# Cached keys stored feature by head by token in each page, and no key transposes in the sample group's scores

### What does this kernel compute?

```python
DEC_BATCH = 8; DEC_SEQ = 4; PAST_LEN = 512; PAGE_SIZE = 128; N_HEADS = 4; QK_HEAD = 128
# cache_k (DEPTH, N_PHYS, PAGE_SIZE, N_HEADS, QK_HEAD), float32
k_past = cache_k[l][page_table].reshape(dec_batch, past_len, N_HEADS, QK_HEAD)
v_past = cache_v[l][page_table].reshape(dec_batch, past_len, N_HEADS, VAL_DIM)
...
s = jnp.einsum('bqhcd,bkhcd->bhcqk', q, k, preferred_element_type=jnp.float32) * (HEAD_DIM ** -0.5)
s = s - slopes[None, :, None, None, None] * dist
s = jnp.where(dist >= 0.0, s, NEG_INF)
p = jax.nn.softmax(s, axis=-1)
a = p[:, :, 0] - lam * p[:, :, 1]
return jnp.einsum('bhqk,bkhe->bqhe', a.astype(v.dtype), v, preferred_element_type=jnp.float32)
```

### What does the change do?

The host hands the key cache over as page, feature, head, token instead of page, token, head, feature; the values keep their layout. A landed key page has a feature in each partition, and the score products read it in place, as four pieces of 128 tokens. The page transposes, the copies out of PSUM, the tiles `kt_s` and their semaphores are gone. The loads of keys 4 to 7 and of the first values wait for finished scores (`s_sss`) and no longer for finished transposes (`s_kp`). Two waits of the output product for the copies are gone as well.

```diff
--- before.py
+++ after.py
@@ -245,7 +245,6 @@
         state, pw = raw[:, 1, 0:512], raw[:, 1, 512:1024].rearrange("p (g n) -> p g n", g=4)
         d_t = [raw[:, 1, 1024:1568], raw[:, 2, 0:544]]
         page = raw[:, 0:4, :].rearrange("p s (a n) -> p (s a) n", a=4)
-        kt_s = [A(A_P, 4, 512), A(A_QT, 4, 512)]
         q_blk = [k_t[:, t, 0:512].rearrange("p (a n) -> p a n", a=16) for t in range(2)]
         pr = A(A_P, 4, 512)
         aa, at_sb = A(A_A, 2, 512), A(A_AT, 2, 512)
@@ -314,8 +313,7 @@
         s_oc, s_o2 = sem("o_reciprocals"), sem("o_squared")
         s_os, s_or, s_on, s_ot, s_oh_, s_ol = (sem(n) for n in ("o_squares", "o_root", "o_normed", "o_transposed", "o_hi", "o_lo"))
         s_pg = [sem(f"pages_loaded{i}") for i in range(4)]
-        s_qb, s_kp, s_sss = sem("q_blocks"), sem("page_groups_transposed"), sem("sample_score_groups")
-        s_kc, s_kd, s_vd = sem("page_t_out_on_scalar"), sem("page_t_out_on_vector"), sem("sample_values_done")
+        s_qb, s_sss, s_vd = sem("q_blocks"), sem("sample_score_groups"), sem("sample_values_done")
         s_smx, s_se, s_sa, s_ptr, s_pe = (sem(n) for n in ("sample_max", "sample_exp", "sample_weights", "sample_wt", "sample_wt_out"))
         s_xr, s_w, s_he = [sem(f"x_reloaded{i}") for i in range(3)], sem("w_out_unit"), sem("h_unit")
         s_h2a = sem("first_h2_stored")
@@ -467,12 +465,12 @@
                 if s == 3:
                     sp.wait_ge(s_ust, 32)
                 if s in (4, 8):
-                    sp.wait_ge(s_kp, s)
+                    sp.wait_ge(s_sss, s)
                 if s == 12:
                     sp.wait_ge(s_vd, 1)
                 for n in range(PAGES):
                     sp.dma_start(page[:, PAGES * (s % 4) + n, :],
-                                 a[cache][0][bass.ds(number[b * PAGES + n], 1)].rearrange("a t h d -> (a t) (h d)")).then_inc(s_pg[s % 4], 16)
+                                 a[cache][0][bass.ds(number[b * PAGES + n], 1)].rearrange("a p h n -> (a p) (h n)")).then_inc(s_pg[s % 4], 16)
 
             for b in range(NB):
                 load_pages("cache_k", b, b)
@@ -898,27 +896,11 @@
                 act_e.wait_ge(s_smx, t + 1)
                 act_e.activation(s_smp[:, t, :], s_smp[:, t, :], ACT.Exp, bias=st[:, 32 + t:33 + t], accum_out=st[:, 34 + t:35 + t]).then_inc(s_se, 1)
 
-            def page_t(g):
-
-                act_e.wait_ge(s_kp, g + 1)
-                if g == 1:
-                    act_e.wait_ge(s_qb, 2)
-                if g >= 2:
-                    act_e.wait_ge(s_sss, g - 1)
-                for b in range(2):
-                    act_e.activation(kt_s[g % 2][:, b, :], ps[:, b, :], ACT.Copy).then_inc(s_kc, 1)
-
-            page_t(0)
             o_square(3)
-            page_t(1)
             o_root(3, P)
-            page_t(2)
             o_scale(3)
-            page_t(3)
             o_hi(3)
             sample_exp(0)
-            for g in range(4, 8):
-                page_t(g)
             sample_exp(1)
             act_e.wait_ge(s_sss, 2 * H)
             start = Chunks(PRO, 0)
@@ -1221,22 +1203,9 @@
                 weights(i)
                 if i % 4 == 1 and i >= 9:
                     o_lo(i // 4 - 2)
-            def page_t(g):
-
-                v.wait_ge(s_kp, g + 1)
-                if g >= 2:
-                    v.wait_ge(s_sss, g - 1)
-                for b in range(2, 4):
-                    v.tensor_copy(kt_s[g % 2][:, b, :], ps[:, b, :]).then_inc(s_kd, 1)
-
             sample_queries()
             o_lo(2)
-            page_t(0)
-            page_t(1)
             o_recip(3)
-            page_t(2)
-            page_t(3)
-
 
             def sample_softmax(t):
                 v.wait_ge(s_sss, H * (t + 1))
@@ -1640,35 +1607,21 @@
                         last = pe.matmul(ps[:, 6 + qt % 2, P * h:P * h + P], at_sb[:, (i - 1) % 2, P * k:P * k + P], v_nat[:, k, P * h:P * h + P], start=k == 0, stop=k == qt)
                     last.then_inc(s_pv, 1)
 
-            def page_transposes(g):
+            def sample_scores(g):
 
                 t, h = g // H, g % H
                 if g == 0:
                     pe.wait_ge(s_sb, 16)
-                for b in range(4):
-                    if h == 0:
-                        pe.wait_ge(s_pg[b], 64 * (t + 1))
-                    if g >= 1:
-                        pe.wait_ge(s_kc if b < 2 else s_kd, 2 * g - 1 + b % 2)
-                    if g == 4 and b == 2:
-                        pe.wait_ge(s_he, 4)
-                    for k in range(PAGES):
-                        last = pe.transpose(ps[:, b, P * k:P * k + P], page[:, PAGES * b + k, P * h:P * h + P], ident)
-                last.then_inc(s_kp, 1)
-
-            def sample_scores(g):
-
-                t, h = g // H, g % H
-                if g == 0:
                     pe.wait_ge(s_ate, 16)
                     pe.wait_ge(s_qb, 2)
                 if g == 4:
                     pe.wait_ge(s_smx, 1)
                     pe.wait_ge(s_ol, 3)
-                pe.wait_ge(s_kc, 2 * g + 2)
-                pe.wait_ge(s_kd, 2 * g + 2)
+                if h == 0:
+                    for b in range(4):
+                        pe.wait_ge(s_pg[b], 64 * (t + 1))
                 for b in range(4):
-                    pe.matmul(ps[32 * b:32 * b + 32, B_SS + t, :], q_blk[t][:, H * b + h, :], kt_s[g % 2][:, b, :], start=h == 0, stop=h == H - 1,
+                    pe.matmul(ps[32 * b:32 * b + 32, B_SS + t, :], q_blk[t][:, H * b + h, :], page[:, PAGES * b:PAGES * b + PAGES, P * h:P * h + P], start=h == 0, stop=h == H - 1,
                               tile_position=(0, 32 * b))
                 for b in range(4):
                     last = pe.matmul(ps[32 * b:32 * b + 32, B_NEW, 32 * t:32 * t + 32], q_blk[t][:, H * b + h, :], k_t[:, h, 512:544],
@@ -1676,10 +1629,7 @@
                 last.then_inc(s_sss, 1)
 
             def sample_group(t):
-                page_transposes(4 * t)
                 for h in range(H):
-                    if h + 1 < H:
-                        page_transposes(4 * t + h + 1)
                     sample_scores(4 * t + h)
 
             def sample_transposes(t):
@@ -1714,8 +1664,6 @@
                     i = OUT_UNITS.index((t, c))
                     if t == 0:
                         pe.wait_ge(s_lo, 8 + c + 1)
-                    if i < 2 or 4 <= i < 6:
-                        pe.wait_ge(s_kd, 8 + 8 * (i // 4))
                     if i >= 2:
                         pe.wait_ge(s_he, i - 1)
                     w = [wv[0][(8 + c) % RING], wv[1][(8 + c) % RING]]
@@ -1911,6 +1859,7 @@
     from concourse.bass_utils import run_bass_kernel_spmd as run
 
     arrays = {n: np.ascontiguousarray(v) for n, v in inputs.items()}
+    arrays["cache_k"] = np.ascontiguousarray(arrays["cache_k"].transpose(0, 1, 4, 3, 2))
     arrays.update(constants())
     nc = bacc.Bacc("TRN2", target_bir_lowering=False, num_devices=1)
     program(nc, {n: (v.shape, v.dtype) for n, v in arrays.items()})
```

### Where does the old version spend its time?

One profiled execution on the slowest core, in us unless ns is written; L12 is line 12 of the kernel. 1 busy time (PEld: TensorE's weight loads), 2 busy tenths in 40 slices (PEclk: granted clock), 3 DMA queues, 4 the chain that ended last, 5 costly groups with the idle time before them and its releaser, 6 DMA issues.

```text
span 1391.2 us, 34927 instructions
## 1 busy us (share of the span) xinstructions
PE 1306.1 (94%) x15154; PEld 702.0 (50%) x15155; DVE 383.0 (28%) x634; ACT 269.6 (19%) x586; POOL 311.0 (22%) x319
## 2 busy tenths in 40 slices
PE   5999779997998999999999999999999999999993
PEld 5999547995343333333333444555444444444442
DVE  4322584256211112222211112212111111222112
ACT  5432584132010111111111111111110100110012
POOL 1100000102613322223232222222322222222212
PEclk9999889996999999999999999999999999999997
DMA  8523404666799999999999999999999999999975
GB/s 241 149 75 124 153 1 152 242 226 278 298 412 414 388 418 417 418 415 417 416 414 412 413 416 415 416 417 415 416 412 413 414 415 415 412 415 415 409 302 163
DMA packets 76231, 472.02 MB, mean 339 GB/s; under 512 B 14638, under 2 KB 36266, under 8 KB 51505
## 3 DMA queue, kind: packets, MB, share of 16 engines
q1 hardware_dynamic: 54121, 443.38, 78.0%
q0 software_dynamic: 22064, 27.99, 7.9%
HBM read 457.02 MB, written 21.81 MB: 344 GB/s over the span
## 4 chain that ended last, share of the span: by engine, by line
PE 67%; DMA 22%; DVE 4%; issue 2%; ACT 2%; POOL 2%; SPq 1%; POOLq 0%; ACTq 0%; DVEq 0%
PE ps L1812 32%; PE ps L1838 18%; PE ps L1530 11%; DMA raw<-w 8%; DMA freed<-w 8%; DMA sum_rows<-arena 2%; DMA sum_rows<-arena,idx_s 1%; PE ps L1656 1%; POOL slot_table L654 1%; PE ps L1706 1%; DVE arena L1181 1%; DMA raw<-w_in 1%; DVE stats L1185 1%; SPq L474 1%; DMA raw<-cache_v 1%
## 5 line engine op out<-in xcount | busy, mean ns | idle before, releaser
L1812 PE MATMUL ps<-freed,arena 128*32 128x512 f32 x2976 | 333.2, 595 | 5.7 <-DVE arena L1370 3.2
L1812 PE MATMUL ps<-raw,arena 128*32 128x512 f32 x2976 | 333.0, 594 | 1.1 <-DMA raw<-w 1.0
L1838 PE MATMUL ps<-freed,act_t 128*32 128x256 f32 x5952 | 327.3, 379 | 2.1 <-DMA freed<-w 2.1
L1838 PEld LDWEIGHTS ps<-freed,act_t 128*32 128x32 f32 x5952 | 212.4, 110 | 126.1 <-issue 23.0
L1410 DVE TENSOR_TENSOR arena<-ps,arena 128x512 f32<-128x512 f32 x64 | 58.3, 953 | 605.6 <-PE ps L1812 605.6
L1812 PEld LDWEIGHTS ps<-freed,arena 128*32 128x32 f32 x2976 | 103.5, 110 | 212.6 <-issue 199.4
L1812 PEld LDWEIGHTS ps<-raw,arena 128*32 128x32 f32 x2976 | 100.5, 110 | 216.5 <-issue 198.3
L636 POOL DMA_INDIRECT arena<-h_rows,idx_g x87 | 91.6, 1053 | 524.7 <-issue 523.7
L646 POOL DMA_INDIRECT sum_rows<-arena,idx_s x87 | 137.3, 1578 | 100.6 <-issue 98.1
L1530 PE MATMUL ps<-hi,t_hi 128*128 128x256 f32 x400 | 116.3, 291 | 3.5 <-ACT raw L807 2.1
L1530 PE MATMUL ps<-lo,t_hi 128*128 128x256 f32 x400 | 114.5, 286 | 0.0
(11 more groups left out here) (259 smaller groups left out, 889.2 us busy)
## 6 DMA issues: line engine op xcount, KB each, us to landing
freed<-w SPq DMA_DIRECT2D x128, 2048.0 KB, 19.9
raw<-w SPq DMA_DIRECT2D x64, 2048.0 KB, 19.7
raw<-w_in SPq DMA_DIRECT2D x8, 1024.0 KB, 6.8
raw<-cache_k SPq DMA_DIRECT2D x32, 256.0 KB, 4.7
raw<-cache_v SPq DMA_DIRECT2D x32, 256.0 KB, 5.5
raw<-w_out SPq DMA_DIRECT2D x4, 1024.0 KB, 5.0
raw<-x_prompt SPq DMA_DIRECT2D x4, 512.0 KB, 4.0
arena<-x_prompt POOLq DMA_DIRECT2D x4, 512.0 KB, 5.8
```

The costliest lines, as they stand in the source:

```text
L1812: last = pe.matmul(ps[TR * b:TR * b + TR, i, :], x_of[:, at:at + TR], w[:, 512 * b:512 * b + 512], start=j == 0, stop=j == W1C - 1, tile_p ...
L1838: last = pe.matmul(ps[TR * b:TR * b + TR, 3 + i, 0:QD], act_of[:, at:at + TR], w[:, col:col + QD], start=g == 0 and half == 0, stop=g == W ...
```

### What were the times without the change?

| what | before |
| --- | --- |
| time, median of 3 runs (lowest to highest) | 1394.13 us (1391.05 to 1395.88) |
| time of the profiled execution | 1392.96 us |
| its span | 1391.2 us |
| PE busy | 1306.1 us, 94% |
| VectorE (DVE) busy | 383.0 us, 28% |
| ScalarE (ACT) busy | 269.6 us, 19% |
| data moved | 472.02 MB, mean 339 GB/s |
| granted TensorE clock, mean | 0.972 of full speed |

### Did it help?

Run time went down by 0.96%.

| what | before | after |
| --- | --- | --- |
| median (lowest to highest) | 1393.06 us (1391.05 to 1395.88), 4 runs | 1378.40 us (1374.6 to 1380.73), 4 runs |
| ratio to before, 95% interval | | 0.9904 (0.9875 to 0.9933) |
| span of the profiled execution | 1391.2 us | 1378.8 us |
| matmul records on PE | 15154 | 15026 |
| DVE busy, ACT busy | 383.0, 269.6 us | 368.4, 252.9 us |

What follows compares the result with a forecast made beforehand. The prediction took TensorE to set the pace where the change acts: 17 us gross less 2.5 us given back leaves 14.5, and 1394.1 - 14.5 gives 1379.6 us, range 1375.5 to 1387.

Steps and rivals of the forecast that it cites:

- TensorE sets the pace there, and nothing new is added: Sample group's two score rounds: TensorE paces them; removing transposes adds no device work, same 2 KB pieces and product shape.
- The route to a slower kernel: Score products reading four pieces 2 KB apart at quarter rate: about 9.5 us lost, 1403.6 us; chance of slower 0.02.
- Two rounds of 12.9 us become two of 4.5, 17 us gross: Sample score rounds: without transposes and eviction waits, four heads take about 4.5 us, each round losing 8.4 us.
- The second keys, now asked for earlier than TensorE's work shrank, cost a wait of 1.5 to 2.5 us: Before round two: a transfer of almost 14 us against 0.7 + 11.5 us of work, so PE waits 1.5 to 2.5 us.
- ScalarE's normalization costs 0.5 us at most: After round one: normalization of the last prompt tile costs another 0.5 us at most.
- The value pages hide behind 14.6 us of products and more: After round two: value pages, asked for at its end, have 14.6 us of products and more to hide in.
- 2.5 us are given back, 14.5 stay: Sample group's attention: losses put at 2.5 us of the 17 us gross gain, leaving 14.5 us.
- What follows is released by this chain: Behind the sample group: routing and experts start earlier, so the shift reaches the end; the expert stretch runs no faster.

### Why was the prediction right, and where it was not?

Main cause. TensorE was the busy engine of the sample group's attention, and the change took 128 page transposes out of its instruction stream. With only these transposes put back, and the copies out of PSUM still gone, the kernel took 1393.06 us beside 1391.51 us of the kernel before (14 runs of it; 1393.06 us in four others); without them it took 1378.4 us. The gain is TensorE's time; the saved 17 us of ScalarE and 15 us of VectorE were off the path, except for 2.2 us in which TensorE had waited for the copies.

- "TensorE sets the pace there, and nothing new is added": right. A head's scores read in place from four pieces 2 KB apart went by at 0.92 us a head, against 1.00 us from the contiguous copy with transposes between. The route to a slower kernel, products at a quarter of their rate, did not come about.
- "Two rounds of 12.9 us become two of 4.5, 17 us gross": right in kind, a little low. Undisturbed, a round of scores takes 3.8 to 3.9 us, so the gross gain is about 18 us. The 4.5 us carried over a pause that existed only because transposes stood between the heads.
- "The second keys, now asked for earlier than TensorE's work shrank, cost a wait of 1.5 to 2.5 us": right in the wait, it was 2.1 us, but with two errors that nearly cancel. The prediction read almost 14 us for the transfer; in the kernel before the last of these pages landed at 235.5 us, 15.4 us after the first request, and in the kernel after it took 14.9 us, so the reloads of x beside it made it no longer. TensorE had 12.9 us to hide it in and not 12.2, as its wait for ScalarE fell inside.
- The clock after that wait was not in the prediction. The granted clock fell to 0.50, that is to the 1.2 GHz level, and cost 1.7 us more. In a kernel that only asked for some late inputs later, the same 2.1 us of idle time left the clock at 1.00, and so did the 2.6 us of idle time before the values in the kernel with the change itself. Why it fell that one time stays open. The Trainium skill (TensorE: Matmul & The Clock Gate, Part 1, "What's actually happening") calls the number of products at the low level at a kernel's start run-variable; here, in the middle of a kernel, the same wait went both ways.
- "ScalarE's normalization costs 0.5 us at most": it was 1.0 us.
- "The value pages hide behind 14.6 us of products and more": this step failed. The work behind their request was 17.9 us, but the values landed 20.4 us after it, so TensorE waited 2.6 us. The prediction gave no transfer time for them; the 14 us that it read for the second keys would have fitted. But beside the values GpSimd asks for 1.85 MB of other inputs on the same event, and 6.1 MB were moved instead of 4.2, in the kernel before too. There the values landed 19.6 us after their first request, at 264.6 us, and were used from 265.5 us on: 0.9 us to spare, which only the trace of before could have told. The change used that up and more. With the transposes gone the request waits for the round's scores, where it had gone out 2.5 us before they ended, and the transfer took 0.8 us longer. With 0.8 MB of the other inputs asked for after the values, these landed after 17.6 us and the wait was gone; with no page loads after the first set neither page wait was left.
- "2.5 us are given back, 14.5 stay": the term was mis-sized. The losses were 2.1 + 1.7 + 1.0 + 2.6 = 7.4 us, against a gross gain of about 18 us and 0.5 us from the second values; the stretch from the sample group's first instruction to the first weight request became 11.5 us shorter (69.5 instead of 81.0 us). What follows is released by this chain, as forecast, and comes earlier by as much, give or take what varies from run to run.
- The forecast of 1379.6 us lies close to the measured 1378.4 us partly by luck. The traces support a gain of 11.5 us, and the end-to-end gain is known only as 9 to 17 us: 14.7 us by the medians of four runs each, 13.1 us against the 14 later runs of the kernel before. In six profiled kernels the stretch from the first weight request to the end varied between 1094.6 and 1100.8 us, and the kernel before's happened to be the longest. This goes with the granted clock in the 60 us behind that request, 0.77 in the kernel before, 0.80 in the one after and 0.86 to 0.89 in the others. It is no effect of the change, as the kernel with the transposes back, whose work there is that of the other two, had 0.86; what lowers it is not known.

### What carries over to other kernels?

When work is taken off the pacing engine, list every transfer that this work was hiding, with all that is requested on the same event. Read from the trace before when each transfer was requested, when its last byte landed and when it was first used, and compare its length with the work that is left: here two of three page loads turned into 4.7 us of waits, and one of them had had 0.9 us to spare. Order requests by when they are needed; 0.8 MB of inputs that are needed late, asked for beside those needed next, made up the 2.6 us wait for the values. And judge small variants by the length of the stretch that they touch, since the untouched parts of this kernel varied by up to 6 us.

### What did the runs show of the hardware?

A landing can come well behind the bulk of its bytes. Windows of the kernel after (length, busy PE, PEld, DVE, ACT, POOL with counts; granted clock; DMA share; GB/s); the last value page was asked for at 245.2 us and landed at 256.1 us:

```profile
252.00:254.00 2.00, 1.63 (x14) 1.42 (x12) 0.56 (x4) 0.00 (x0) 0.00 (x0) 1.00 0.71 262
254.00:256.00 2.00, 0.00 (x0) 0.00 (x0) 0.38 (x3) 0.00 (x0) 0.00 (x0) 1.00 0.05 19
```

TensorE stood idle through 254 to 256 us, while the DMA engines moved only 19 GB/s. A wait for a transfer therefore ended some 2 us later than the bandwidth alone says. The DMA share of 0.05 is less than one engine of 16 busy. The Trainium skill (DMA: Bandwidth & Descriptors, "Why a DMA increments its semaphore by 16 and not by 1") says that a transfer runs on up to 16 engines that finish independently, and each signals behind its own data; the small share agrees, though the view does not tell the engines apart.

The granted clock at the end of the prompt's attention differed between executions: 0.50 from 205 to 209 us in the kernel after, 1.00 from 207 us on in the one before. The same instructions ahead of the change ended anywhere from 209.4 to 212.1 us in the six profiled kernels. While the routing was computed the granted clock was 0.77 to 0.89, and the kernel with 0.77 began the gather of rows that waits for the routing's results 53.8 us after the first weight request, the one with 0.89 after 50.3 us.
